# The order of ScalarE's first projection step, and the place of two low parts around the attention heads

## The edit

On ScalarE, `evac_scaled` of item 0 and the splits of item 1 are taken out of the loop over the steps (which now starts at 1) and laid between the other work of the start: the squares of `x` go before the split of slot 3, the split of slot 0 for item 1 goes before the silu of `c`, and the bias copies go behind the split of slot 1. On VectorE, the wait for the silu moves to the first modulation sum; the low part of slot 2 of the output projection leaves the third step and takes the place that the low part of slot 3 had behind the heads, and the latter moves behind the last two turned low parts.

```diff
@@ ScalarE @@
-            for s in (2, 3):
-                split(s, Q_QKV)
-            for i in range(TT):
-                act.wait_ge(x_in[i], 16)
-                sc.activation(y[:, i, :], res[:, i, :], ACT.Square, accum_out=ss[:, i:i + 1]).then_inc(n_sq, 1)
-            act.wait_ge(c_in, 16)
-            sc.activation(crow[:], crow[:], ACT.Silu).then_inc(c_ready, 1)
-
-            act.wait_ge(dist_in, 16)
-            act.wait_ge(consts_in, 16)
-            act.wait_ge(used[0], 1)
-            sc.copy(distb, dist[:, 0:384])
-            sc.copy(causb[:], dist[:, 384:768])
-            sc.copy(identb[:], ident)
-            for h in range(H1):
-                ins = sc.mul(slopeb[:, h, :], ident, 2.0 ** -(8.0 * (h + 1) / H1))
-            ins.then_inc(bias_ready, 1)
-            act.wait_ge(bias_ready, 1)
...
-            with act.Fori(0, N_QKV - 1) as t:
+            split(2, Q_QKV)
+            for i in range(TT):
+                act.wait_ge(x_in[i], 16)
+                sc.activation(y[:, i, :], res[:, i, :], ACT.Square, accum_out=ss[:, i:i + 1]).then_inc(n_sq, 1)
+            split(3, Q_QKV)
+            split(0, Q_QKV + 1)
+            act.wait_ge(c_in, 16)
+            sc.activation(crow[:], crow[:], ACT.Silu).then_inc(c_ready, 1)
+            evac_scaled(0, 0)
+            split(1, Q_QKV + 1)
+            act.wait_ge(dist_in, 16)
+            act.wait_ge(consts_in, 16)
+            sc.copy(distb, dist[:, 0:384])
+            sc.copy(causb[:], dist[:, 384:768])
+            sc.copy(identb[:], ident)
+            for h in range(H1):
+                ins = sc.mul(slopeb[:, h, :], ident, 2.0 ** -(8.0 * (h + 1) / H1))
+            ins.then_inc(bias_ready, 1)
+            split(2, Q_QKV + 1)
+            evac_scaled(0, 1)
+            split(3, Q_QKV + 1)
+            act.wait_ge(bias_ready, 1)
+            with act.Fori(1, N_QKV - 1) as t:
                 for p in range(2):
                     split(2 * p, t + 1)
                     evac_scaled(t, p)
@@ VectorE @@
             for s in (2, 3):
                 split(s, Q_QKV)
-            v.wait_ge(c_ready, 1)
 
             def qkv_step(t, first=False, last=False):
 
...
                 if last:
                     split(1, t + 1)
                     head_maxima(1, 7)
-                    split(2, t + 1)
                 else:
+                    if first:
+                        v.wait_ge(c_ready, 1)
                     ada(t, 0)
                     ada(t, 1)
                     split(3, t + 1)
...
             turn_low(0, 1)
-            split(3, Q_WO)
+            split(2, Q_WO)
             turn_low(0, 2)
             turn_low(0, 3)
+            split(3, Q_WO)
             ada(A_WO, 0)
             ada(A_WO, 1)
```

## The computation

```python
def first_block(x, norm_mix_pre, norm_mix_post, ..., attn_w_qkv, attn_w_o, ...):
    h = x
    u = rms_norm(h, norm_mix_pre[0])
    u = moba_attention(u, attn_w_qkv[0], attn_w_o[0])
    h = h + rms_norm(u, norm_mix_post[0])
    u = squared_relu_mlp(rms_norm(h, norm_ffn_pre[0]), w_up[0], w_down[0])
    return h + rms_norm(u, norm_ffn_post[0])

def moba_attention(x, w_qkv, w_o):          # 256 tokens are one block here
    q, k, v = jnp.split(x @ w_qkv, 3, axis=-1)
    ...
    s_own = jnp.einsum('bhqd,bhkd->bhqk', q_blk, k_own) - slopes[:, None, None] * dist_own
    s_own = jnp.where(dist_own >= 0, s_own, -jnp.inf)
    ...
    return o @ w_o

def second_block(x, c, ada_w, ada_b, ...):
    c_act = jax.nn.silu(c)
    mods = jnp.einsum('bd,lde->lbe', c_act, ada_w) + ada_b[:, None, :]
    ...
```

## The kernel as it stood

| | us |
|---|---|
| median of 3 | 1053.04 |
| lowest, highest | 1052.87, 1056.0 |
| the profiled execution's own time | 1054.72 |
| its span | 1052.9 |

### Profiler output for the unedited kernel

The page is one execution under the profiler, slowest core; times in us unless marked ns, Lnnn a source line. Parts: engine busy times, 40 slices in busy tenths (PEclk is TensorE's granted clock), DMA queues, the critical chain, the costliest instruction groups (busy, mean ns, idle before and its releaser), DMA issues.

```text
span 1052.9 us, 15301 instructions
## 1 busy us (share of the span) xinstructions
PE 1012.4 (96%) x5776; PEld 829.5 (79%) x5776; DVE 743.5 (71%) x980; ACT 508.8 (48%) x649; POOL 109.6 (10%) x139
## 2 busy tenths in 40 slices
PE   9898999999989999889999999989989989999998
PEld 6687778888877888778788888868878777888886
DVE  4676768686667879998896776888827786454454
ACT  5636265444544585653443443435357635344341
POOL 1000010000001000760200000002911200000000
PEclk9899999999999999999999999999999999999999
DMA  9976349798735977006598989555340236465541
GB/s 350 363 279 231 119 157 365 266 384 303 259 111 206 359 262 253 20 2 220 160 384 315 327 301 334 226 200 171 119 157 7 80 121 200 167 208 179 203 140 60
DMA packets 112948, 225.56 MB, mean 214 GB/s; under 512 B 4833, under 2 KB 58353, under 8 KB 112897
## 3 DMA queue, kind: packets, MB, share of 16 engines
q1 hardware_dynamic: 112048, 222.34, 59.6%
q0 software_dynamic: 704, 2.43, 0.8%
q10 hardware_dynamic: 144, 0.10, 0.1%
HBM read 223.80 MB, written 1.05 MB: 214 GB/s over the span
## 4 chain that ended last, share of the span: by engine, by line
PE 83%; DVE 10%; ACT 3%; issue 2%; DMA 1%; SPq 1%; POOL 0%; DVEq 0%; ACTq 0%; PEldq 0%
PE psum L1750 78%; DVE arena L1200 2%; DVE wlo L1145 2%; DMA raw<-in_attn_w_qkv 1%; PE psum L2376 1%; PE psum L2218 1%; DVE arena L1246 1%; ACT whi L716 1%; PE psum L2090 1%; DVE arena L1463 1%; DVE adaw L1416 1%; DVE adaw L1161 1%; DVE res L1251 1%; PE psum L2293 0%; PE psum L1768 0%
## 5 line engine op out<-in xcount | busy, mean ns | idle before, releaser
L1145 DVE TENSOR_TENSOR wlo<-raw,whi 128x2048 fp32r<-128x2048 f32 (+1 forms) x160 | 316.7, 1996 | 149.2 <-ACT whi L716 149.1
L1750 PE MATMUL psum<-whi,xhi 128*128 128x512 f32 x880 | 350.1, 398 | 11.3 <-DVE xlo L1208 6.0
L1750 PE MATMUL psum<-whi,xlo 128*128 128x512 f32 x880 | 344.2, 391 | 0.0
L1750 PE MATMUL psum<-wlo,xhi 128*128 128x512 f32 x880 | 342.9, 391 | 0.0
L716 ACT CAST whi<-raw 128x2048 fp32r<-128x2048 f32 (+1 forms) x160 | 266.7, 1675 | 149.7 <-PE psum L1750 124.1
L1750 PEld LDWEIGHTS psum<-whi,xhi 128*128 128x128 f32 x880 | 166.1, 189 | 48.8 <-issue 14.6
L1750 PEld LDWEIGHTS psum<-whi,xlo 128*128 128x128 f32 x880 | 166.0, 189 | 35.3
L1750 PEld LDWEIGHTS psum<-wlo,xhi 128*128 128x128 f32 x880 | 166.3, 189 | 32.8
L1161 DVE SCALAR_TENSOR_TENSOR adaw<-adaw,crow 128x1024 f32<-128x1024 f32 x112 | 131.6, 1220 | 0.6 <-DMA adaw<-in_ada_w 0.6
L1750 PE MATMUL psum<-whi,hhi 128*128 128x512 f32 x304 | 119.3, 393 | 4.7 <-DVE wlo L1145 2.5
L1750 PE MATMUL psum<-whi,hlo 128*128 128x512 f32 x304 | 118.4, 389 | 0.0
(11 more groups left out here) (266 smaller groups left out, 967.0 us busy)
## 6 DMA issues: line engine op xcount, KB each, us to landing
adaw<-in_ada_w SPq DMA_DIRECT2D x48, 1024.0 KB, 6.9
raw<-in_ffn_w_in SPq DMA_DIRECT2D x88, 512.0 KB
raw<-in_ffn_w_out SPq DMA_DIRECT2D x44, 512.0 KB
raw<-in_w_up SPq DMA_DIRECT2D x16, 1024.0 KB
raw<-in_w_down SPq DMA_DIRECT2D x16, 1024.0 KB
raw<-in_hgrn_w_in SPq DMA_DIRECT2D x16, 1024.0 KB
raw<-in_attn_w_qkv SPq DMA_DIRECT2D x10, 1024.0 KB
adaw<-in_kv_ada_w SPq DMA_DIRECT2D x8, 1024.0 KB, 7.6
```

The costliest lines, as they stand in the source:

```text
L1145: ve.tensor_tensor(wlo[:, s, 0:width], raw[:, s, 0:width], whi[:, s, 0:width].bitcast(F32), ALU.subtract).then_inc(lo_ready[s], 1)
L1750: return te.matmul(dst, lhsT, rhs, start=start, stop=stop, skip_group_check=open_)
```

## Measured

The kernel needs nearly the same time, 0.25% less.

The change takes the kernel from 1053.49 us (median of 20 runs, 1052.87 to 1056.0) to 1050.78 us (median of 20, 1048.94 to 1053.88): ratio 0.9975, 95% interval 0.9968 to 0.9982. The profiled execution took 1051.14 us.

The account below looks back on a forecast made before the run. The prediction took TensorE (96% busy) to bound the kernel, so its idle and half-clock places count: 1053.0 - 7.3 - 1.2 + 2.2 = about 1046.8 us, range 1045.0 to 1049.8.

Parts of the forecast that it names:

- The start: End of first projection step: earlier slot 0 split removes TensorE's 4.42 us idle and the half clock behind; 7.3 us off.
- the heads: Slot 2's low part leaves the chain ahead of the copy TensorE awaits, with 1.23 us idle; 1.2 us off.
- The wait for the residual: Slot 3's low part ahead of VectorE's run up to the residual: TensorE's wait grows 0.86 to 3.1 us; 2.2 added.
- the clock behind that wait: Rival: the longer wait near 128 us also halves the clock, 2.85 us come back, 1049.7 us; one chance in four.

Follow-up runs that it names:

- ScalarE's part alone: The changed kernel with the output projection's two low parts (slots 2 and 3) back in their old places; 1051.0 us, ratio 0.9969 to the kernel before.

## Afterwards

### Why the prediction was wrong

It was right that the kernel gets faster, wrong on the size: 6.7 us below the median were forecast, 2.7 us (ratio 0.9975) measured. That is 0.25%, where more than 0.3% had been given a chance of 0.88. Up to the second tile behind the residual, at some 137 us, the sum was to be 7.3 + 1.2 - 2.2 = 6.3 us; the traces give 2.1 us. The start was sized too large, because no wait for a transfer was in it; the heads and the longer wait were sized about right; and the clock behind that wait was left out of the sum.

**The start: forecast 7.3 us, measured 5.4, with ScalarE's part alone 4.2.** The mechanism was right: with the split ahead of silu and bias copies, TensorE's idle time of 4.42 us fell to 0.55 us and the 5.7 us at half clock behind it vanished. Two transfers came later than assumed, and the waits for them, 0.55 and 1.24 us, make up nearly all of the 1.9 us that are missing.

- The second step's slot 0 was taken to land near 25.4 us; ScalarE got it at 26.74, and at 27.25 to 27.8 in the other five kernels with the new start, where TensorE waited 1.22 to 1.52 us. The DMA engines moved 381 to 405 GB/s in every stretch of 2 us from 14 to 32 us. A likely part of it: the squares come earlier now, so GpSimd issues its 0.5 MB load of the norm's gain at 21.3 us instead of 28.0 (the two lines below, after and before), into the same full engines; at 390 GB/s that is 1.3 us. No run moved this load, so the cause is not shown. By the Trainium skill, "DMA: Bandwidth & Descriptors", section "Queues, rings and completion order", each DMA engine takes turns between the queues it has work for. The trace is in keeping with it and does not prove it: GpSimd's load landed 7.5 us after its issue, beside 1 MB transfers that the other queue had issued earlier.

```profile
21.27 0.54 POOL L600 DMA_DIRECT2D gain_b<-in_norm_mix_post  x1
```

```profile
27.96 0.54 POOL L600 DMA_DIRECT2D gain_b<-in_norm_mix_post  x1
```

- The output projection's slot 0 moved only 5.4 us (74.68 to 69.24) where TensorE had come 6.8 us nearer. ScalarE splits it ahead of the first head's q and k, so TensorE waited 1.24 us (1.95 with ScalarE's part alone), where it had not waited at all. With that transfer issued ahead of two modulation blocks the wait vanished, and the kernel took 1049.19 us (4.6 us below the kernel before, in an interval that overlaps the full change's). The forecast followed the slots of the projection and took no wait for this one, though in the trace before ScalarE had already waited 11.34 us for it.

**The heads: forecast 1.2 us, measured 1.5.** Sound. Without slot 2's low part VectorE's copy comes in time, and the output projection starts 6.9 us earlier where the first scores were 5.4 us earlier.

**The wait for the residual: forecast 2.2 us, measured 2.2.** Sized right: 0.86 to 3.06 us. That it is VectorE's unbroken run that costs it is shown by moving the modulation sums behind the residual: no wait was left, with slot 3's low part still in its late place.

**The clock behind that wait: left out of the sum at one chance in four; measured 2.7 us in the trace of the full change.** In the traces this is the largest single miss. The granted clock fell to 0.50 (1.2 GHz) within the 3.06 us without work, and the stretch between two groups of transposes grew from 8.33 to 11.02 us. With 18 filling matmuls in the wait, and nothing else changed, it took 8.37 us at full clock, and the time went from 2.7 to 4.6 us below the kernel before, with intervals that overlap. A price of 2.85 us stood in the forecast, right in size for this trace. The chance was too low: in the three traces that had this wait unfilled the clock fell each time, at costs of 2.7, 1.4 and 1.6 us, and the trace of the kernel before already showed the clock at half behind a shorter wait, the 2.33 us up to 467.21. In the timed runs of the changed kernel the cost is smaller than in its trace: the median lies 1.8 us above the one run whose mean granted clock was 1.000, and that is the price of all its falls together.

So the main cause of the measured outcome, in sizes of the two traces: the early split gains 5.4 us up to the first scores, slot 2's low part taken out of the third step gains 1.5 us in the heads, and 4.9 us of the 6.9 are given back behind the heads, 2.2 by a longer wait and 2.7 by the clock that falls in it.

**Why traces and medians differ.** In every trace TensorE also waits 2.32 to 2.34 us in another place, a wait that ends between 460.6 and 467.7 us. The clock fell behind that same wait in five of the eight profiled executions (the kernel before among them) and stayed at 1.00 in three (the changed kernel among them); it is worth about 1.5 us, which is why the span fell by 3.6 us although 2.1 had been gained by 137 us. Of the 20 timed runs of the changed kernel one had a mean granted clock of 1.000 and took 1048.94 us, eleven had 0.998 and took 1049.93 to 1050.90, eight had 0.994 to 0.996 and took 1050.95 to 1053.88. At a mean clock of 1.000 the kernel with the filled wait took 1049.05 us, no different from 1048.94: by these two runs the filling acts through the clock alone.

By the Trainium skill, "TensorE: Matmul & The Clock Gate", section "Part 1: The HAM clock gate (the "warmup" mystery)", the number of matmuls that run at the low clock at the start of a kernel varies from run to run of one and the same kernel. These runs show the like in the middle of kernels: the cost was 2.7, 1.4 and 1.6 us behind waits of 3.06 and 3.07 us in three kernels. What decides it in a given execution is open here.

The kernel that has the modulation sums behind the residual gained 5.5 us on the changed one in the traces up to 135 us, but only 1.4 us more in the median (1048.91 us, ratio 0.9961 with an interval of 0.9947 to 0.9975). 2.7 of the 5.5 are the clock, which costs the changed kernel less in most runs, and 0.7 go into a new wait behind. Compared at one clock the two agree better: at a mean of 1.000 they took 1046.53 and 1048.94 us, at 0.998 they took 1048.32 to 1049.07 and 1049.93 to 1050.90.

### What to carry to other kernels

Price a wait of TensorE together with the clock behind it: where a change makes a wait as long as one behind which a trace already shows the clock at half, the fall belongs in the sum and not among the rivals, and cheap matmuls in the wait show how much of the loss it is. When an engine is to start earlier on transferred data, move every transfer on its new path forward in thought as well, those of other queues that the new order sets free, and those that are issued late because their queue waits for an engine. When ratios of some tenths of a per cent are compared, read the gain at milestones of the two traces beside the median, since a clock that falls by chance elsewhere can hide or feign it.

### What the runs showed of the hardware

The same wait had different outcomes. Behind 2.33 us of idle TensorE the clock fell in five executions of eight, behind 3.06 to 3.07 us in three traces of three, behind 4.42 to 4.46 us in two of two (once with 5.7 us of work at half clock, once with some 3 us), behind the waits of up to 1.95 us at the start and ahead of the heads never. Once, in the trace with the filled wait, it fell near 855 us behind waits of 0.58 and 1.55 us, which the kernel before has as well (0.58 and 1.56 us), without a fall. The sum of the losses is run-dependent at the size of this change: within one kernel, mean clocks of 1.000 and 0.994 to 0.995 were 4.4 to 4.9 us apart.
